# A recurrence's input columns turned to channel-major order by VectorE and transfers instead of TensorE

**Profile.** How to read it: one execution, slowest core, us unless ns; L and a number is a source line. 1 busy time by engine, 2 the same in 40 slices (tenths; PEclk the granted TensorE clock), 3 DMA queues, 4 the chain that set the end, 5 groups by cost and what they waited for, 6 DMA issues and landing times.

```text
span 876.6 us, 10557 instructions
## 1 busy us (share of the span) xinstructions
PE 867.0 (99%) x4128; PEld 726.2 (83%) x4128; DVE 597.5 (68%) x692; ACT 453.5 (52%) x558; POOL 257.4 (29%) x425
## 2 busy tenths in 40 slices
PE   8999999999999999999999999999999999999997
PEld 6788888888888888788888888888999888888885
DVE  6767665567877757577666666446979866777774
ACT  6645444445445556446444445435887544444433
POOL 2544443003251103000244446000390004444560
PEclk9999999999999999999999999999999999999999
DMA  9976666455763545755666666556434348666631
GB/s 342 367 242 220 219 217 221 148 192 179 293 218 117 193 154 173 253 191 192 246 216 218 216 216 220 192 193 246 181 108 187 144 176 298 217 221 214 222 117 49
DMA packets 42049, 180.34 MB, mean 206 GB/s; under 512 B 13344, under 2 KB 14416, under 8 KB 23056
## 3 DMA queue, kind: packets, MB, share of 16 engines
q1 hardware_dynamic: 28720, 161.76, 51.3%
q0 software_dynamic: 12992, 17.64, 7.2%
q10 hardware_dynamic: 288, 0.27, 0.1%
HBM read 167.05 MB, written 1.05 MB: 192 GB/s over the span
## 4 chain that ended last, share of the span: by engine, by line
PE 90%; DVE 3%; ACT 2%; DMA 2%; SPq 2%; issue 1%; DVEq 0%; ACTq 0%
PE acc L1619 25%; PE acc L1620 25%; PE acc L1621 25%; DMA raw<-weights 2%; PE acc L1816 2%; PE acc L1982 2%; PE acc L1980 2%; PE acc L1981 2%; DVE w_lo L1003 1%; SPq L419 1%; PE aux L1965 1%; PE aux L1737 1%; ACT w_hi L564 1%; PE acc L1818 1%; PE aux L1619 1%; PE aux L1620 1%
## 5 line engine op out<-in xcount | busy, mean ns | idle before, releaser
L1003 DVE TENSOR_TENSOR w_lo<-raw,w_hi 128x2048 fp32r<-128x2048 f32 x147 | 338.2, 2306 | 130.5 <-ACT w_hi L564 130.4
L564 ACT ACTIVATE w_hi<-raw 128x2048 fp32r<-128x2048 f32 x145 | 276.4, 1914 | 62.2 <-DMA raw<-weights 61.8
L1619 PE MATMUL acc<-w_hi,xT 128*128 128x512 f32 x760 | 298.4, 393 | 0.5 <-DVE w_lo L1003 0.5
L1621 PE MATMUL acc<-w_hi,xT 128*128 128x512 f32 x760 | 296.1, 390 | 0.0
L1620 PE MATMUL acc<-w_lo,xT 128*128 128x512 f32 x760 | 295.8, 389 | 0.0
L1619 PEld LDWEIGHTS acc<-w_hi,xT 128*128 128x128 f32 x760 | 142.7, 188 | 30.3 <-DVE w_lo L1003 0.9
L1621 PEld LDWEIGHTS acc<-w_hi,xT 128*128 128x128 f32 x760 | 142.6, 188 | 30.2
L1620 PEld LDWEIGHTS acc<-w_lo,xT 128*128 128x128 f32 x760 | 142.8, 188 | 28.7
L471 POOL DMA_DIRECT2D hT_raw<-turned x192 | 109.3, 578 | 122.4 <-DVE turned L1163 121.2
L550 POOL DMA_DIRECT2D b_moved<-b_turned x112 | 63.4, 574 | 71.6 <-DVE b_turned L1523 69.9
L1619 PE MATMUL acc<-w_hi,hT_hi 128*128 128x512 f32 x176 | 68.6, 390 | 0.0
(11 more groups left out here) (232 smaller groups left out, 1027.7 us busy)
## 6 DMA issues: line engine op xcount, KB each, us to landing
raw<-weights SPq DMA_DIRECT2D x147, 1024.0 KB, 5.0
hT_raw<-turned POOLq DMA_DIRECT2D x160, 32.0 KB, 2.7
gain_pre<-gains POOLq DMA_DIRECT2D x5, 512.0 KB, 5.1
b_moved<-b_turned POOLq DMA_DIRECT2D x80, 32.0 KB, 2.4
raw<-weights SPq DMA_DIRECT2D x4, 512.0 KB, 7.9
gain_post<-gains POOLq DMA_DIRECT2D x3, 512.0 KB, 5.8
gate_w<-gate_w_in POOLq DMA_DIRECT2D x1, 1536.0 KB, 8.7
x_turned<-x_turned_in SPq DMA_DIRECT2D x4, 256.0 KB, 5.4
```

Of the source, the lines that this page charges most:

```text
L564: a.activation(w_hi[:, g % RING], raw[:, g % RING], ACT.Copy).then_inc(hi_done, 1)
L1003: v.tensor_tensor(w_lo[:, slot], raw[:, slot], w_hi[:, slot].bitcast(F32), ALU.subtract)\
L1619: m.matmul(dst, hi[:, k, cols], w_hi[:, slot, w], start=first, stop=False)
L1621: return m.matmul(dst, lo[:, k, cols], w_hi[:, slot, w], start=False, stop=last)
```

**Timings so far.**

- time, median of 3 runs: 878.2 us (878.16 to 878.37)
- the profiled execution: 878.54 us, span 876.6 us
- TensorE busy: 867.0 us, 99% of the span, granted clock 0.999
- VectorE busy: 597.5 us, 68%
- ScalarE busy: 453.5 us, 52%
- GpSimd busy: 257.4 us, 29%
- VectorE `w_lo`, one group: 2306 ns, x147
- ScalarE `w_hi`, one group: 1914 ns, x145
- weight transfer of 1 MB, issue to landing: 5.0 us, median of 147

**Computes.**

```python
WIDTH = 1536; LRU_HEADS = 12; LRU_BLOCK = 128; CONV_A = 4

def causal_depthwise_conv(u, w, b=None):
    k_width = w.shape[0]
    s = u.shape[1]
    up = jnp.pad(u, ((0, 0), (k_width - 1, 0), (0, 0)))
    out = up[:, 0:s] * w[0]
    for k in range(1, k_width):
        out = out + up[:, k:k + s] * w[k]
    if b is not None:
        out = out + b
    return out

def rg_lru(u, gate_w, gate_b, lam):
    bsz, s, w = u.shape
    uh = u.reshape(bsz, s, LRU_HEADS, LRU_BLOCK)
    g = jnp.einsum('bshi,hio->bsho', uh, gate_w) + gate_b
    g = jax.nn.sigmoid(g.astype(jnp.float32))
    r = g[..., :LRU_BLOCK].reshape(bsz, s, w)
    i = g[..., LRU_BLOCK:].reshape(bsz, s, w)
    log_a = -LRU_C * r * jax.nn.softplus(-lam.astype(jnp.float32))
    a = jnp.exp(log_a)
    mult = jnp.sqrt(-jnp.expm1(2.0 * log_a))
    bterm = mult * (i * u.astype(jnp.float32))
    ...
    _, h = lax.associative_scan(combine, (a, bterm), axis=1)
    return h.astype(u.dtype)

def recurrent_mixer(h, w_in, conv_w, conv_b, gate_w, gate_b, lam, w_out):
    u = jnp.einsum('bsd,dc->bsc', h, w_in)
    gate, xb = u[..., :WIDTH], u[..., WIDTH:]
    xb = causal_depthwise_conv(xb, conv_w, conv_b)
    y = rg_lru(xb, gate_w, gate_b, lam)
    return jnp.einsum('bsc,cd->bsd', y * jax.nn.silu(gate), w_out)
```

**Modification.** The copies of the column tiles by ScalarE and the sixteen transposes by TensorE are gone. VectorE reads each half of a column tile out of PSUM and turns it in blocks of 32 x 32 (`turn_columns`); then sixteen transfers per column tile, each of 32 partitions by 1 KB, eight on SyncE's queue and eight on GpSimd's, carry the blocks to their partitions (`a_moves`), and ScalarE copies the result into token order (`in_order`), from where the convolution reads it. The column tiles hold channel pairs 1, 2 and 4, 5; the first two pair tiles hold pairs 0 and 3. The gate products have four banks of `aux` in place of two, and stand before other halves of the pair products.

```diff
@@ -58,7 +58,7 @@
 ACC_READERS = {"f1_in": "V" * 11, "f1_out": "V", "mix_in": "AVVVVVVVVAAAA", "na_out": "V", "mix_out": "V",
-               "f2_in": "V" * 11, "f2_out": "V", "a_in": "AA", "a_out": "V", "b_in": "V" * 12, "b_out": "V"}
+               "f2_in": "V" * 11, "f2_out": "V", "a_in": "VV", "a_out": "V", "b_in": "V" * 12, "b_out": "V"}
 ACC_ORDER = "".join(ACC_READERS.values())
@@ -67,7 +67,7 @@
                ("merged", 4), ("t2", 4), ("t3", 4),
-               ("a_in", 4), ("t4", 4)]
+               ("t4", 4)]
 FIRST_FILL = {name: sum(n for _, n in FILL_COUNTS[:i]) for i, (name, _) in enumerate(FILL_COUNTS)}
@@ -84,6 +84,7 @@
 A_STRAIGHT, A_PAIRS = 4, 8
+CONV_OF_PAIR, CONV_OF_TILE = (0, 3), (1, 4)
 B_LOTS = [(0, 2), (2, 2), (4, 2), (6, 2), (8, 2), (10, 1), (11, 1)]
@@ -234,7 +235,9 @@
         gate_w = at("gate_w", [P, CH, 2, P], F32, area + 51200)
-        a_stage = [at("a_stage0", [P, T, 512], F32, area + 63488), at("a_stage1", [P, T, 512], F32, temp_at)]
+        a_turned = [at(f"a_turned{j}", [P, QUADS, 4, T, 32], F32, place) for j, place in enumerate((area + 63488, temp_at))]
+        a_moved = [at(f"a_moved{j}", [P, QUADS, 4, T, 32], F32, place) for j, place in enumerate((area + 36864, temp_at + 4096))]
+        a_x = [at(f"a_x{j}", [P, 4, S], F32, area + 40960 + 4096 * j) for j in range(2)]
         yg_0 = at("yg_0", [P, 4, 512], F32, temp_at)
@@ -328,6 +331,10 @@
         gate_w_in_s = sem("gate_w_in_s")
+        a_landed = [sem(f"a_landed{j}") for j in range(2)]
+        a_rest_landed = [sem(f"a_rest_landed{j}") for j in range(2)]
+        a_x_ready = sem("a_x_ready")
+        x_convolved = sem("x_convolved")
         conv_head = sem("conv_head")
@@ -371,6 +378,23 @@
+        def a_moves(j, rows):
+
+            for i in rows:
+                for q in range(QUADS):
+                    yield (a_moved[j][32 * q:32 * q + 32, i].rearrange("p c t b -> p (c t b)"),
+                           a_turned[j][32 * i:32 * i + 32, q].rearrange("p c t b -> p (c t b)"))
+
+        def a_turns(j):
+
+            return ACC_ORDER[:FIRST_ACC["a_in"] + j + 1].count("V")
+
+        def conv_source(f, k):
+
+            if f in CONV_OF_PAIR:
+                return pair_bank(CONV_OF_PAIR.index(f))[:, k * S:(k + 1) * S]
+            return a_x[f // 3][:, 2 * ((f - 1) % 3) + k]
+
         block = ctx.enter_context(nc.Block())
@@ -412,6 +436,12 @@
                     spread_nv()
+                if g - RING in (FIRST_GROUP["a_in"] + 1, FIRST_GROUP["a_in"] + 3):
+                    j = (g - RING - FIRST_GROUP["a_in"]) // 2
+                    for t in range(T):
+                        sp.wait_ge(acc_free_dve[t], a_turns(j))
+                    for dst, src in a_moves(j, range(QUADS // 2)):
+                        sp.dma_start(dst, src).then_inc(a_landed[j], 16)
                 if g - RING == FIRST_GROUP["mix_in"] + 22:
@@ -528,6 +558,11 @@
             load_gains(4, None, 7)
+            for j in range(2):
+                for t in range(T):
+                    pool.wait_ge(acc_free_dve[t], a_turns(j))
+                for dst, src in a_moves(j, range(QUADS // 2, QUADS)):
+                    pool.dma_start(dst, src).then_inc(a_rest_landed[j], 16)
             def input_gates(chunks):
@@ -823,25 +858,24 @@
-            g0, c0, f0 = FIRST_GROUP["a_in"], FIRST_ACC["a_in"], FIRST_FILL["a_in"]
+            g0, c0 = FIRST_GROUP["a_in"], FIRST_ACC["a_in"]
             def conv_start(f):
-                if f < A_STRAIGHT:
-                    act.wait_ge(bank_full, f0 + f + 1)
+                if f in CONV_OF_PAIR:
+                    act.wait_ge(pair_full, CONV_OF_PAIR.index(f) + 1)
                 else:
-                    act.wait_ge(pair_full, f - A_STRAIGHT + 1)
-                source = aux[:, f % 2] if f < A_STRAIGHT else pair_bank(f - A_STRAIGHT)
+                    act.wait_ge(a_x_ready, f // 3 + 1)
                 for k in range(2):
                     ch = 2 * f + k
-                    a.activation(u[:, ch], source[:, k * S:(k + 1) * S], ACT.Identity,
+                    a.activation(u[:, ch], conv_source(f, k), ACT.Identity,
                                  bias=conv_ab[:, ch:ch + 1], scale=conv_a[:, ch, 3:4]).then_inc(conv_head, 1)
...
                 act.wait_ge(g_full, ch + 1)
                 for k in range(2):
-                    i = a.activation(ri[:, ch, k], aux[:, 2 + ch % 2, k * S:(k + 1) * S],
+                    i = a.activation(ri[:, ch, k], aux[:, ch % 4, k * S:(k + 1) * S],
                                      ACT.Tanh if k else ACT.Sigmoid, bias=gate_b[:, ch, k:k + 1],
@@ -865,10 +899,12 @@
-            def stage_columns(c, t):
-
-                act.wait_ge(acc_full[t], c0 + c + 1)
-                act_frees(t, a.activation(a_stage[c][:, t], acc[:, t, c], ACT.Copy))
+            def in_order(j):
+
+                act.wait_ge(a_landed[j], 8 * MOVES)
+                act.wait_ge(a_rest_landed[j], 8 * MOVES)
+                a.activation(a_x[j].rearrange("p c (t i b) -> p (c t) i b", t=T, b=32),
+                             a_moved[j].rearrange("p i c t b -> p (c t) i b"), ACT.Copy).then_inc(a_x_ready, 1)
@@ -876,32 +912,27 @@
             a_out = FIRST_GROUP["a_out"]
-            round_to(g0 + 4)
-            stage_columns(0, 0)
-            round_to(g0 + 5)
-            stage_columns(1, 0)
-            round_to(g0 + 6)
-            stage_columns(0, 1)
+            round_to(g0 + 7)
+            in_order(0)
             conv_start(0)
             conv_start(1)
-            round_to(g0 + 7)
-            stage_columns(1, 1)
             round_to(g0 + 8)
             conv_start(2)
             conv_start(3)
-            conv_start(4)
             gates_of(0)
             gates_of(1)
+            in_order(1)
+            conv_start(4)
+            conv_start(5)
             round_to(g0 + 9)
             gates_of(2)
             gates_of(3)
-            round_to(g0 + 10)
-            conv_start(5)
             gates_of(4)
             gates_of(5)
-            round_to(g0 + 11)
+            round_to(g0 + 10)
             gates_of(6)
             gates_of(7)
+            round_to(g0 + 11)
             gate_tanh(0)
@@ -1399,20 +1430,25 @@
-            g0, c0, f0 = FIRST_GROUP["a_in"], FIRST_ACC["a_in"], FIRST_FILL["a_in"]
+            g0, c0 = FIRST_GROUP["a_in"], FIRST_ACC["a_in"]
             def conv_rest(f):
                 dve.wait_ge(conv_head, 2 * f + 2)
-                source = aux[:, f % 2] if f < A_STRAIGHT else pair_bank(f - A_STRAIGHT)
                 for lag in (1, 2, 3):
                     for k in range(2):
                         ch = 2 * f + k
-                        i = v.scalar_tensor_tensor(u[:, ch, lag:], source[:, k * S:(k + 1) * S - lag],
+                        i = v.scalar_tensor_tensor(u[:, ch, lag:], conv_source(f, k)[:, 0:S - lag],
                                                    conv_a[:, ch, 3 - lag:4 - lag], u[:, ch, lag:], ALU.mult, ALU.add)
                         if k == 1 and lag < 3:
                             step(i)
-                i.then_inc(bank_free if f < A_STRAIGHT else pair_taken, 1)
+                i.then_inc(pair_taken if f in CONV_OF_PAIR else x_convolved, 1)
+
+            def turn_columns(j, t):
+
+                dve.wait_ge(acc_full[t], c0 + j + 1)
+                v.transpose(a_turned[j][:, :, :, t].rearrange("p q c b -> p c q b"),
+                            acc[:, t, j].rearrange("p (c q b) -> p c q b", c=4, b=32)).then_inc(acc_free_dve[t], 1)
@@ -1460,14 +1496,19 @@
             a_out = FIRST_GROUP["a_out"]
+            turn_columns(0, 0)
+            turn_columns(1, 0)
+            low_to(g0 + 5)
+            turn_columns(0, 1)
             low_to(g0 + 6)
+            turn_columns(1, 1)
+            low_to(g0 + 7)
             conv_rest(0)
             conv_rest(1)
...
             conv_rest(3)
             conv_rest(4)
-            low_to(g0 + 9)
             conv_rest(5)
@@ -1762,7 +1803,7 @@
-            def first_columns(n, st, in_last=None):
+            def first_columns(n, st):
@@ -1775,7 +1816,7 @@
                 column_tile(g0, 0, 1, operand(1))
-                column_tile(g0 + 2, 1, 1, in_last)
+                column_tile(g0 + 2, 1, 1)
@@ -1934,35 +1975,23 @@
-            g0, c0, f0 = FIRST_GROUP["a_in"], FIRST_ACC["a_in"], FIRST_FILL["a_in"]
-
-            n_act = ACC_ORDER[:c0].count("A")
-
-            def staged_transposes(c):
-
-                for t in range(T):
-                    pe.wait_ge(acc_free_act[t], n_act + c + 1)
-                for f in (2 * c, 2 * c + 1):
-                    pe.wait_ge(bank_free, f0 + max(0, f - 1))
-                    for j in range(2):
-                        for t in range(T):
-                            col = (2 * (f % 2) + j) * P
-                            i = m.transpose(aux[:, f % 2, j * S + t * P:j * S + (t + 1) * P],
-                                            a_stage[c][:, t, col:col + P], ident[:])
-                    i.then_inc(bank_full, 1)
```

(32 more changed lines are left out.)

**After the run.** The kernel now needs 0.72% more time.

The changed kernel takes 884.7 us (median of 4 runs, 884.02 to 885.18) where the kernel before took 878.25 us in the same comparison: a ratio of 1.0072, 95% interval 1.006 to 1.0085. It is 6.5 us slower. The profiled execution took 885.18 us with a span of 883.4 us.

A forecast was written before the change was run, and what follows sets the result against it. The prediction took TensorE to bound the recurrence's input projection, hardly pausing from 601 us. From 878.2 us it took 1.75 for the transposes and 0.1 for a pause, giving 876.3 us, range 875.6 to 878.4.

The forecast's parts named there:

- 1.75 us of TensorE's sixteen transposes: Input projection, TensorE: the first eight transposes give 0.88 us, the second eight 0.87, all of it expected to come off the time.
- 0.1 us of pauses: TensorE around the gate products: a pause of some 0.1 us that may go too.
- The turns: VectorE turning four tiles of staged columns, claimed to take 0.7 us each and to lie beside TensorE's work.
- eight moves: GpSimd issuing eight moves for each column tile, 0.57 us each, SyncE issuing the other eight.
- the order on ScalarE: ScalarE putting each column in order, an estimated 1.2 us for its 1,024 elements.
- the estimate was 619: First column, complete near 609 us, should lie in order near 619, about when the first pair tile is full.
- The rival that I priced: Moves queue behind 1 MB weight transfers, land 4 us late, TensorE waits: 880.4 us; slower side given 0.12.
- Everything is on the path.: Input projection: the transposes' whole 1.75 us on TensorE was claimed to shorten the kernel.
- The room behind the last pair tile: ScalarE idle 1.96 us for the last pair, so the tail can barely follow a TensorE 1.8 us earlier.
- A tap was priced at 0.48 us: A convolution's six VectorE steps were claimed to take 6 x 0.48 = 2.9 us.
- the third convolution: Claimed to end near 631.6 us, with channel 4 asking for it near 632: holds, with little room.
- The gates come later: Gates of channels 0 and 1 near 626 us, before the third pair; channels 2 to 5 near 630.

**Why the prediction was wrong.**

The prediction was 876.3 us (875.6 to 878.4), a gain of the 1.75 us of TensorE's sixteen transposes and of 0.1 us of pauses. The measured time is 884.7 us, 6.5 us slower than before.

**The main cause of the outcome.** The change delays the chain of gate input, product with the rate, scan and y, which runs through GpSimd and VectorE and was almost as late as TensorE already. In this chain GpSimd forms the gated inputs, VectorE the convolutions' later steps ("taps", 36 short instructions) and then three products with the rate; the third of these needs GpSimd's last result. It starts at 668.67 us of the span instead of 661.55; call that start T3. In eleven kernels, the two compared here and nine variants, the time of the profiled execution was T3 plus 216.5 to 217.1 us. Both legs of the chain are late, side by side. In the changed kernel VectorE's is the later one, working without a pause up to T3, while GpSimd ends at 664.15 us; mending one uncovers the other:

- *VectorE, by its taps.* The change moves one operand of 24 taps from PSUM to SBUF, so that both their inputs lie in SBUF, as GpSimd's do. Beside GpSimd's gate work a tap takes some 0.87 us, alone 0.45; eighteen of them cost 4.36 + 10.61 us instead of about 8.0, 7.0 us more. With these taps reading a bank of PSUM in its place (other channels' numbers, the same amount of work) and nothing else changed, all took 0.47 to 0.48 us, TensorE's waits of 2.8 us at the gate products vanished, and the time was 882.9 us, 1.8 less. In the kernel before, moving the operand of 18 taps to SBUF doubled them likewise, to a median of 894 ns, and cost 0.9 us.
- *GpSimd, by what it is given and when.* It gets channel 2 at 635.8 us instead of 630.1, and its later instructions meet VectorE's weight splits (the low part `w_lo` of a weight group), where one takes 2.7 us instead of 0.73. With fast taps it ended at 666.0 us, 8.9 later than before, and VectorE waited 3.74 us for it. Holding GpSimd back from 630.1 to 634.5 us in the kernel before, and nothing else, cost 1.6 us. Holding it back until the taps were done in the changed kernel kept every tap under 0.49 us, but GpSimd ended at 673.2 us and the kernel took 889.98 us (one run), 5.3 more than the changed one.

The Trainium skill, "SBUF — State Buffer", section "Who interferes with whom", says that a VectorE instruction with two SBUF inputs contends with a GpSimd instruction that reads SBUF, and calls the port pair that the two share an exclusive lock. The traces agree that they contend: 842 ns as the median of the taps with both inputs in SBUF, 474 with one in PSUM, and GpSimd at 2.7 us beside a weight split of 2.3. They do not show a lock held for an instruction's whole length: a tap of 0.44 us and a GpSimd instruction of 0.74 one after the other would need 1.2 us, and in the changed kernel such a pair passed every 0.87 us.

**What was right.** The transposes did leave TensorE's stream: the first pair tile starts at 614.5 us, right behind the columns. The turns took 0.72 us, GpSimd issued eight moves in 3.9 to 4.0 us, the order on ScalarE took 1.06 us, and the first columns lay in order at 619.6 us where the estimate was 619. The rival that I priced, moves landing 4 us late with 880.4 us as the outcome, did not happen. The slower side came by another way.

**The steps that failed.**

1. The prediction said of the transposes: "Everything is on the path." TensorE's 1.75 us were, as long as nothing behind it was as late; but VectorE's tail left 0.3 to 0.5 us. That comes from the time behind T3: 217.0 us in the kernel before, where TensorE did not wait for this chain, and 216.5 to 216.7 in the nine kernels where it did. With T3 where it was before, the gain could have been about that, by this estimate, and inside the noise. I looked for TensorE's waits and found none, and did not ask how far the next engine was from making one.
2. The room behind the last pair tile was read from ScalarE's idle 1.96 us before the last pair. The tail was VectorE's: busy 19.8 of the 20 us from 660 to 680 in the kernel before. An idle row of one engine says nothing of the engine that it will wait for next.
3. A tap was priced at 0.48 us from a row with its source in `aux`, PSUM. Its source moved to SBUF, and the row no longer held beside GpSimd: the third convolution ended at 633.3 us where the prediction had 631.6, and TensorE waited 0.83 us for it, then 1.93 us at the last gate products. The trace of the kernel before had a sign of it: the weight splits, whose inputs both lie in SBUF, stood beside GpSimd instructions of 2.8 us instead of 0.74.
4. GpSimd's forming of the gated inputs was left out of the sum altogether. The gates come later by the new order on TensorE and ScalarE; I followed them only as far as TensorE would wait. GpSimd got channel 2 5.7 us later and ended 7.1 us later than before.

**What stays open.** With fast taps and earlier gates the kernel was still at 882.3 us, 4.0 above the kernel before, and with two of the three later taps of each convolution left out and earlier gates at 881.8. So mending both legs in this way gave back 2.4 of the 6.5 us, and the larger part of the loss remains. In both kernels T3 waited for GpSimd (1.52 and 0.70 us), whose second twelve instructions took 23.4 and 22.6 us instead of 16.9. The traces show the likely reason: VectorE's splits of two weight groups, which ended at 638.9 us before, stand at 640.5 to 645.5 and 639.5 to 645.0 us there, so that more of GpSimd's list lies beside splits, and GpSimd idled 2.0 us for channel 6. That is argued from the traces; no run moved the splits alone. Nor is GpSimd the whole of it: in both kernels VectorE itself ended the split before T3 only at 664.1 us, so without a wait for GpSimd T3 would still come some 2.5 us later than the 661.55 of before. That split took 2.71 us there instead of 2.29, with GpSimd still at work beside it, and ScalarE began the terms that VectorE's products need at 651.1 us instead of 649.5. No run tells these apart, nor the late gates from the columns that come by transfers. Nor did any run have T3 early enough to show TensorE's 1.75 us as a gain.

**What to carry to other kernels.**

When work leaves the engine that bounds a stage, measure how much room the next chain has before you count the gain: here it was an estimated 0.3 to 0.5 us, against 1.75 us to be gained. When an operand of a VectorE instruction moves from PSUM to SBUF, price the instruction by a row with two SBUF inputs and GpSimd at work, 0.87 us against 0.45 here. When one late chain is mended and the time hardly moves, look for a second one that ends at nearly the same place, and find the instruction in which they meet.

**What the runs showed of the hardware.**

- Taps with both inputs in SBUF and GpSimd instructions that read SBUF went at one pace: in the changed kernel twelve taps took 10.61 us while GpSimd started one instruction every 0.87 us, against 0.76 us beside taps from PSUM. VectorE lost half its pace, GpSimd little.
- Beside a weight split, a long VectorE instruction, GpSimd lost more: its 0.74 us became 2.7, while the split of 2.28 us became 2.7.
- The transfers of 32 KB in rows of 1 KB took 5.7 us (SyncE's queue) and 5.1 us (GpSimd's) from issue to landing at the median, beside weight transfers. The later mixer's moves of the same size took 2.2 us.
- Behind a wait of 3.8 us TensorE's granted clock was at the lower of its levels (0.50 of full, 1.2 GHz). The windows of the changed kernel with taps from PSUM (us, PE, PEld, DVE, ACT and POOL busy, PEclk, DMA share, GB/s):

```profile
672.00:674.00 2.00, 0.00 (x0) 0.00 (x0) 2.00 (x5) 1.74 (x4) 0.00 (x0) 0.86 0.91 373
674.00:676.00 2.00, 1.72 (x4) 1.47 (x5) 1.97 (x4) 2.00 (x2) 0.00 (x0) 0.50 0.27 115
676.00:678.00 2.00, 2.00 (x6) 1.52 (x6) 1.97 (x4) 0.26 (x1) 0.00 (x0) 0.50 0.00 0
678.00:680.00 2.00, 2.00 (x7) 1.52 (x6) 2.00 (x4) 0.41 (x1) 0.00 (x0) 0.50 0.00 0
```

I find no cost of the slow stretch by itself: the time behind T3, the start of the third product with the rate, was 216.6 us, and 216.7 in two kernels whose granted clock stayed at full speed throughout this stage. TensorE was following VectorE's chain there.
